# Scores of the last layer's attention in three rounded products over chunks of 256 keys

## The edit

Queries and keys of a group are now held as two parts each. ScalarE's copy out of bank 6 writes a rounded part, and VectorE subtracts this from the same bank and writes the rest. A unit's scores are then, for each of three chunks of 256 keys, three products: rounded query with rounded key, rest of the query with rounded key, rounded query with rest of the key. The rests take space that held the tokens, so the tokens are loaded from memory again at the attention's end, and the addition of the residual waits for them. Other buffers, slots and the moments of some weight loads move with it: the output weights and the fourth block of w_ada are loaded behind unit 47.

```diff
@@ -167,7 +167,7 @@
         RCL = ctx.enter_context(nc.sbuf_tensor("RCL", [128, 2048], FR))
-        ctx.enter_context(nc.sbuf_tensor("gap4", [128, 2048], F32))
+        RKL = ctx.enter_context(nc.sbuf_tensor("RKL", [128, 2048], FR))
         RWL2 = ctx.enter_context(nc.sbuf_tensor("RWL2", [128, 2048], FR))
@@ -288,7 +288,7 @@
 
-        two, eight, ten = [0, 1], [0, 1, 2, 3, 6, 9, 4, 5], [4, 2, 0, 1, 3, 11, 9, 6, 5, 10]
+        two, eight, ten = [0, 1], [0, 1, 2, 3, 6, 9, 4, 5], [4, 6, 0, 1, 3, 11, 9, 2, 5, 10]
 
@@ -301,7 +301,7 @@
                 if (nm, l, e, h) == ("gate", 1, 1, 0):
-                    ada_loads(1, [5], [6, 5])
+                    ada_loads(1, [5], [2, 5])
                 src = T[f"w_exp_{nm}_2"][l, e, h * 512:h * 512 + 512, :]
@@ -341,10 +341,9 @@
         add(("qup",), T["w_q_up_2"][0].rearrange("(c p) n -> p c n", p=128), (2, 1536), 1)
-        ada_loads(1, [3], [6, 5], (0,))
         for i in range(2):
             colchunk(("outo", i), T["w_out_odd_2"][0], i * 512, i * 512 + 512, two)
-        ada_loads(1, [3], [6, 5], (1,))
+        ada_loads(1, [3], [5, 2])
         ada_loads(1, [4], [3, 7])
@@ -846,7 +845,14 @@
             q = u["cell"] if u.get("row") is not None else u["q"]
-            if u.get("khl"):
+            if u.get("qs"):
+                (qh, ql), (kh, kl) = u["qs"], u["ks"]
+                for n in range(3):
+                    dst = PS[:, p0 + n // 2, 256 * (n % 2):256 * (n % 2) + 256]
+                    pe.matmul(dst, qh, kh[n], start=True, stop=False)
+                    pe.matmul(dst, ql, kh[n], start=False, stop=False)
+                    m = pe.matmul(dst, qh, kl[n], start=False, stop=True)
+            elif u.get("khl"):
                 at = 0
@@ -1168,6 +1174,7 @@
                 h, j = n // 4, n % 4
+                G.wait_ge(f"dx{j}", 4)
                 dst = XALL[:, j, 512 * h:512 * h + 512]
@@ -2934,16 +2941,27 @@
         rstd_mem("x1", 3)
-        cqT = AR[:, F0:F0 + 1024].rearrange("p (c t) -> p c t", c=2)
-        ckT = AR[:, F0 + 1024:F0 + 1792]
-        krn = AR[:, F0 + 1792:F0 + 1984].rearrange("p (j f) -> p j f", j=6)
-        TM = AR[:, F0 + 1984:F0 + 2496].rearrange("p (s j c f) -> p s j c f", s=2, j=4, c=2)
-        GRP = []
-        for i in range(2):
-            o_ = F0 + 9152 - 6656 * i
-            GRP.append((AR[0:96, o_:o_ + 2048].rearrange("p (h t) -> p h t", h=4),
-                        AR[0:96, o_ + 2048:o_ + 5120].rearrange("p (h t) -> p h t", h=4),
-                        AR[:, o_ + 5120:o_ + 6656].rearrange("p (j n) -> p j n", j=6)))
+        L0_ = F0 + 11776
+        cqT = AR[:, L0_:L0_ + 1024].rearrange("p (c t) -> p c t", c=2)
+        ckT = AR[:, L0_ + 1024:L0_ + 1792]
+        krn = AR[:, L0_ + 1792:L0_ + 1984].rearrange("p (j f) -> p j f", j=6)
+        TM = AR[:, L0_ + 1984:L0_ + 2496].rearrange("p (s j c f) -> p s j c f", s=2, j=4, c=2)
+
+        def heads4(a):
+            return a[0:96, :].rearrange("p (h t) -> p h t", h=4)
+
+        R12 = ROL + ROH
+        QHI = [[heads4(R12[n]) for n in (4 * i, 4 * i + 1)] for i in range(2)]
+        KHI = [[heads4(R12[n]) for n in (4 * i + 2, 4 * i + 3, 8 + i)] for i in range(2)]
+        QLO = [[heads4(a[:, 1024 * m:1024 * m + 1024]) for m in range(2)] for a in (RWH[0], RXL[0])]
+        KLO = [[heads4(a) for a in (RKL[:, 0:1024], RKL[:, 1024:2048], RCL[:, 1024:2048])],
+               [heads4(a) for a in (RXL[1][:, 0:1024], RXL[1][:, 1024:2048], RCL[:, 0:1024])]]
+        VGRP = [AR[:, F0 + o:F0 + o + 1536].rearrange("p (j n) -> p j n", j=6) for o in (14272, 10240)]
+
+        def turned_up(gi, k, lo):
+            j, isq = UP[gi][k]
+            sets = ((QLO if isq else KLO) if lo else (QHI if isq else KHI))[gi % 2]
+            return sets[j // 2][:, :, 128 * (j % 2):128 * (j % 2) + 128]
         gmt = AR[:, XN0 + 5760:XN0 + 6016]
@@ -3024,7 +3042,7 @@
             V.wait_ge("grid", "o")
-            V.wait_ge("full", "ada", 1, 1, 0)
+            V.wait_ge("full", "ada", 1, 2, 1)
             for i in range(2):
@@ -3148,7 +3166,7 @@
                     if j < 4:
-                        v.tensor_tensor(AR[:, F0:F0 + 1536].rearrange("p (c t) -> p c t", c=3)[:, :, 128 * j:128 * j + 128],
+                        v.tensor_tensor(AR[:, L0_:L0_ + 1536].rearrange("p (c t) -> p c t", c=3)[:, :, 128 * j:128 * j + 128],
                                         bank(2)[:, 0:384].rearrange("p (c t) -> p c t", c=3),
@@ -3191,7 +3209,7 @@
         STM += [(AR[:, o_:o_ + 512], AR[:, o_ + 512:o_ + 896], AR[:, o_ + 896:o_ + 1024], AR[:, o_ + 1024:o_ + 1056])
-                for o_ in (H0 + 3072, F0 + 2496)]
+                for o_ in (H0 + 3072, F0 + 10240)]
         UP = [[(0, False), (0, True), (1, False), (1, True), (2, False), (2, True), (3, False), (3, True), (4, False),
@@ -3251,8 +3269,7 @@
                 S.wait_ge("full", "ut", gi, k)
-                s.copy(GRP[gi % 2][0 if isq else 1][:, :, 128 * j:128 * j + 128],
-                       bank(S.bank_of(("ut", gi, k)))[0:96, :].rearrange("p (h t) -> p h t", h=4)).then_inc(*S.read("ut", gi, k))
+                s.copy(turned_up(gi, k, False), heads4(bank(S.bank_of(("ut", gi, k))))).then_inc(*S.up("uh", gi, k))
             if i < 10:
@@ -3278,6 +3295,12 @@
         def dve_up(gi, i):
+            if 0 <= i - LAG[gi] < 10:
+                k = i - LAG[gi]
+                grp_free(V, gi)
+                V.wait_ge("uh", gi, k)
+                v.tensor_tensor(turned_up(gi, k, True), heads4(bank(V.bank_of(("ut", gi, k)))),
+                                turned_up(gi, k, False).bitcast(F32), ALU.subtract).then_inc(*V.read("ut", gi, k))
             if 0 <= i - 1 < 10:
@@ -3325,8 +3348,10 @@
                 grp_free(G, gi)
+                if gi == 1:
+                    G.wait_ge("full", "ut", 0, 9)
                 G.wait_ge("read", "up", gi, k)
-                g.tensor_copy(GRP[gi % 2][2][:, j, :].rearrange("p (h f) -> p h f", h=4),
+                g.tensor_copy(VGRP[gi % 2][:, j, :].rearrange("p (h f) -> p h f", h=4),
                               A_.rearrange("p (h f) -> p h f", h=4)[:, :, 64:128]).then_inc(*G.up("upv", gi, j))
@@ -3365,11 +3390,14 @@
 
-            qTg, kTg, Vg = GRP[gi % 2]
+            Vg = VGRP[gi % 2]
             for hp in range(2):
                     for hh in (2 * hp, 2 * hp + 1):
-                        units.append(dict(q=qTg[:, hh, 128 * j:128 * j + 128], k=kTg[:, hh, :], nk=768, ready=ready,
+                        t_ = slice(128 * (j % 2), 128 * (j % 2) + 128)
+                        units.append(dict(q=None, nk=768, ready=ready,
+                                          qs=[a[gi % 2][j // 2][:, hh, t_] for a in (QHI, QLO)],
+                                          ks=[[a[gi % 2][m][:, hh, :] for m in range(3)] for a in (KHI, KLO)],
                                           vready=vready, v=lambda k, hh=hh, Vg=Vg: Vg[:, k, 64 * hh:64 * hh + 64],
@@ -3570,16 +3598,16 @@
                     Q.wait_ge("xw", 0)
+                if key == ("outo", 0):
+                    Q.wait_ge("full", "pv", "o", 47)
                 if key == ("ada", 1, 3, 0):
-                    for j in (4, 5):
-                        Q.wait_ge("full", "xT", j, 1)
-                    Q.wait_ge("sqx", 5)
-                if key == ("ada", 1, 3, 1):
                     Q.wait_ge("full", "pv", "o", 47)
                     Q.wait_ge("full", "pv", "o", 63)
+                    for j in range(4):
+                        sp.dma_start(X[:, j, :], T["x_rows"][128 * j:128 * j + 128, :]).then_inc(*Q.up(f"dx{j}", 4, by=16))
                 if slot == 11 and not no:
```

## The computation

```python
def mla_project(h, w_in, q_norm, w_q_up, kv_norm, w_kv_up, qk_norm):
    cq, ckv, kr = jnp.split(h @ w_in, [MLA_Q_RANK, MLA_Q_RANK + MLA_KV_RANK], axis=-1)
    q = (rmsnorm(cq, q_norm) @ w_q_up).reshape(bsz, t, MLA_HEADS, MLA_NOPE + MLA_ROPE)
    kv = (rmsnorm(ckv, kv_norm) @ w_kv_up).reshape(bsz, t, MLA_HEADS, MLA_NOPE + MLA_VDIM)
    ...
def mla_attend(qn, qr, kn, kr, v, scale):
    s = jnp.einsum('bqhd,bkhd->bhqk', qn, kn) + jnp.einsum('bqhr,bkr->bhqk', qr, kr)
    p = jax.nn.softmax(s.astype(jnp.float32) * scale, axis=-1).astype(v.dtype)
    return jnp.einsum('bhqk,bkhd->bqhd', p, v)
def odd_mixer(...):
    ...
    y_lat = o_l.reshape(bsz, t, MLA_OUT) @ w_out
# second_block, last layer:
x = x + m[:, :, 2] * y_lat
h_lat = modulate(rmsnorm(x, norm_ffn[i]), m[:, :, 3], m[:, :, 4])
x = x + m[:, :, 5] * ec_moe(h_lat, w_router[i], w_exp_gate[i], w_exp_up[i], w_exp_down[i])
```

## Where the time went without the edit

| | us |
|---|---|
| median of 3 runs | 2345.47 (2345.07 to 2347.0) |
| the profiled execution's own time | 2346.49 |
| span of its trace | 2344.4 |
| TensorE matmul busy | 2162.8 (92%) |
| VectorE busy | 972.9 (41%) |
| ScalarE busy | 608.8 (26%) |
| GpSimd busy | 252.6 (11%) |

### Its profile

One profiled execution on the slowest core, in us unless ns is written; L12 is line 12 of the kernel. 1 busy time (PEld: TensorE's weight loads), 2 busy tenths in 40 slices (PEclk: granted clock), 3 DMA queues, 4 the chain that ended last, 5 costly groups with the idle time before them and its releaser, 6 DMA issues.

```text
span 2344.4 us, 34964 instructions
## 1 busy us (share of the span) xinstructions
PE 2162.8 (92%) x14482; PEld 1255.2 (54%) x14482; DVE 972.9 (41%) x2397; ACT 608.8 (26%) x1293; POOL 252.6 (11%) x541
## 2 busy tenths in 40 slices
PE   5999989999888987999999999889999899999897
PEld 3896538996576953444444443556665333333332
DVE  4467655677875441222222223756652411111111
ACT  3244434335555230000000001455541200000000
POOL 0000000001133200000000000422221000000000
PEclk8999999999999998999999999999999999999999
DMA  8225611103000469999999999200034699999998
GB/s 281 90 73 180 242 50 55 55 19 126 1 1 2 145 255 387 399 401 391 392 400 395 390 401 330 81 1 1 1 109 172 253 418 421 420 421 420 421 420 326
DMA packets 109530, 547.89 MB, mean 234 GB/s; under 512 B 8095, under 2 KB 35503, under 8 KB 80446
## 3 DMA queue, kind: packets, MB, share of 16 engines
q1 hardware_dynamic: 102238, 523.12, 55.9%
q0 software_dynamic: 4864, 16.78, 3.1%
q10 hardware_dynamic: 2272, 5.77, 0.7%
HBM read 524.67 MB, written 20.97 MB: 233 GB/s over the span
## 4 chain that ended last, share of the span: by engine, by line
PE 77%; DMA 9%; DVE 7%; ACT 3%; issue 2%; POOL 1%; SPq 1%; DVEq 0%; ACTq 0%; POOLq 0%
PE PS L2612 15%; PE PS L2775 9%; PE PS L2625 7%; DMA AR<-in_w_exp_gate_dram 6%; PE PS L859 5%; PE PS L878 3%; PE PS L1080 3%; PE PS L1152 2%; PE PS L478 2%; PE PS L1992 2%; PE PS L1994 2%; PE PS L1993 2%; PE PS L2738 2%; DMA AR<-in_w_exp_down_dram 2%; PE PS L901 1%
## 5 line engine op out<-in xcount | busy, mean ns | idle before, releaser
L2775 PE MATMUL PS<-AR 128*64 128x512 f32 x1536 | 354.4, 612 | 26.1 <-DMA AR<-in_w_exp_gate_dram 16.8
L2612 PE MATMUL PS<-AR 128*64 128x512 f32 x1536 | 343.5, 599 | 3.0 <-DVE AR L2684 2.0
L2775 PEld LDWEIGHTS PS<-AR 128*64 128x64 f32 x1536 | 111.6, 140 | 241.7 <-issue 221.1
L2612 PEld LDWEIGHTS PS<-AR 128*64 128x64 f32 x1536 | 106.8, 138 | 215.0 <-issue 214.9
L859 PE MATMUL PS<-AR 96*128 96x512 f32 (+3 forms) x480 | 181.3, 495 | 3.6 <-POOL AR L836 1.9
L966 DVE TENSOR_REDUCE AR<-PS 128x1 f32<-128x768 f32 (+1 forms) x160 | 135.9, 849 | 102.1 <-PE PS L859 81.9
L2625 PE MATMUL PS<-AR 128*32 128x256 f32 x3072 | 175.7, 380 | 0.0
L921 ACT ACTIVATE AR<-PS,AR 128x768 f32<-128x768 f32 (+1 forms) x160 | 130.4, 815 | 53.8 <-DVE AR L971 24.5
L2625 PEld LDWEIGHTS PS<-AR 128*32 128x32 f32 x3072 | 94.9, 110 | 76.2 <-issue 15.4
L878 PE MATMUL PS<-AR 128*128 128x128 f32 x800 | 118.4, 278 | 14.3 <-DVE AR L1139 8.2
L859 PEld LDWEIGHTS PS<-AR 96*128 96x128 f32 (+1 forms) x480 | 82.1, 194 | 77.1 <-issue 74.8
(11 more groups left out here) (445 smaller groups left out, 3752.8 us busy)
## 6 DMA issues: line engine op xcount, KB each, us to landing
AR<-in_w_exp_gate_dram SPq DMA_DIRECT2D x64, 2048.0 KB, 17.7
AR<-in_w_exp_up_dram SPq DMA_DIRECT2D x64, 2048.0 KB, 18.3
AR<-in_w_exp_down_dram SPq DMA_DIRECT2D x63, 2048.0 KB, 17.2
AR<-in_w_ada_dram SPq DMA_DIRECT2D x30, 2048.0 KB, 8.8
AR<-in_w_in_dram SPq DMA_DIRECT2D x12, 1024.0 KB, 5.1
AR<-in_w_in_even_dram SPq DMA_DIRECT2D x9, 1024.0 KB, 5.4
AR<-in_w_out_dram SPq DMA_DIRECT2D x2, 2048.0 KB, 14.3
AR<-in_w_out_even_dram SPq DMA_DIRECT2D x4, 1024.0 KB, 12.6
```

The lines of the kernel that those rows point to most:

```text
L2612: t = pe.matmul(bank(b)[64 * q_:64 * q_ + 64, :], op, w[:, c, 512 * q_:512 * q_ + 512], start=(h == 0 and c == 0), stop=(h == 1 and c == 3 ...
L2775: m = pe.matmul(bank(b)[64 * q_:64 * q_ + 64, :], op, w[:, c, 512 * q_:512 * q_ + 512], start=(h == 0 and c == 0), stop=(h == 1 and c == 3 ...
```

## Measured

Change in run time: +1.1%.

| | before | changed |
|---|---|---|
| median, us | 2345.64 (2345.07 to 2347.0, 4 runs) | 2371.41 (2369.79 to 2372.33, 4 runs) |
| ratio to before, 95% interval | | 1.0109 (1.0097 to 1.0121) |
| profiled execution's own time, us | 2346.49 | 2371.86 |
| span of its trace, us | 2344.4 | 2370.2 |

The change makes the kernel 25.8 us slower. The head of the page of the changed kernel: busy time, its share of the span, and instructions.

The account below looks back on a forecast made before the run. TensorE was taken to bound the last 16 attention units, DMA transfers the last experts behind them. Gains of 5 and 7 us, 12 minus 3.5, left about 8.5 us: 2337 us expected, range 2326 to 2350.

Parts of the forecast that it names:

- Products started every 0.12 us, nine in 1.08 us: Scores of one unit in the last layer's attention: nine rounded products take 1.08 us, 0.2 to 0.4 us less per unit.
- The gain of the last 16 units: End of the last layer's attention, no projection left to weave in, TensorE sets the pace: about 5 us gained.
- What the subtraction costs in the woven steps: Other 48 units: VectorE's subtractions mostly eat TensorE's gain in steps with projections; about 24 lighter units still gain 7 us.
- The first group, 1 to 2 us: First group of the last attention: its ten subtractions stand ahead of the first scores and cost 1 to 2 us.
- The PSUM bank of a turned tile let go later, 2 us: Steps that carry projections: the turned tile's PSUM bank is let go 0.7 us later, costing 2 us in all.
- Second token load and moved weights: Attention's end: the 2 MB token load meets a DMA share of only 0.57; it and the later weight loads cost nothing.
- The way to the other side: VectorE becomes the limit wherever it subtracts: 30 times 0.6 us, 18 us against 12 gained, about 2352 us; slower given 0.12.

## Review

### Why the prediction was wrong

Main cause of the outcome: the 40 subtractions cost 35.4 us (2335.98 us without them, 2371.41 with them), and the rest of the change, nine products and moved loads, gained only 10 (2345.97 to 2335.98). They cost that much because each lies on a closed chain that every woven projection passes: turn on TensorE, copy on ScalarE, subtraction and normalisation on VectorE, rotation on GpSimd, next turn. At the end of a group of woven projections, where TensorE has the least other work, the last four turns had stood 5.54, 4.35 and 4.82 us apart and now stand 6.75, 6.85 and 6.26 us apart. That a delay on the chain costs this, with no more load on VectorE, is shown by a kernel without subtractions in which GpSimd, busy 11% of the span, did one 0.73 us operation of each projection twice: it took 2361.88 us, 25.9 more. The half clock of TensorE came with both; how much of the 25.9 us it made up, no run shows. In the changed kernel it is the smaller part: with added products that kept the clock at full, the three group ends took 92.4 us, against 99.5 as changed and 74.3 without the subtraction.

Point by point:

- **Products started every 0.12 us, nine in 1.08 us.** The spacing was right; nine take 1.15 to 1.17 us, since the first takes 0.20 to 0.22. The gain of the last 16 units was put at 5 us and was less: units 49 to 63 (a unit is one head and 128 queries) took 37.9 in place of 39.7 us, a pair 5.42 in place of 5.66. The scores of a unit got 0.1 to 0.2 us shorter (1.40 to 1.17 us, 1.29 to 1.15), but in every second unit this went into a new wait: the next transposes need the bank that ScalarE's copy of 0.91 us is still reading, and the shorter scores no longer cover it.
- **What the subtraction costs in the woven steps.** This is the step that failed. The prediction read that VectorE was busy 14.81 us of 20 and TensorE 17.96, and let the subtraction eat no more than the gain of the heavy steps. It put no loss there at all, beyond 1 to 2 us for the first group and 2 us for the bank. A busy share tells nothing of an operation's place in a chain. The trace before already showed TensorE's turns waiting for GpSimd (12.0 us in 9 waits between 1550 and 1740 us), which in turn waited for VectorE's normalisation. The subtraction entered this chain twice, with its own 0.69 us and with its wait for a turn and a copy. With the subtraction cut to a thirty-second of its size and its wait kept the kernel took 2355.35 us, with the full subtraction and no wait 2362.75 us, against 2335.98 with neither.
- **The first group, 1 to 2 us.** Too little: the attention's first unit came at 1533.8 us, and at 1530.6 without the subtractions, 3.2 us earlier.
- **The PSUM bank of a turned tile let go later, 2 us.** Borne out in size: in the changed kernel TensorE's idle time ahead of weighted sums that waited for the subtraction was 1.9 us in 3 waits. It grows to 13.7 us in 15 waits when the subtraction is moved behind the normalisation. That move made the group ends 14.7 us shorter together, but the kernel only 4.6 us.
- **The granted clock.** It was not in the sum at all. Between 1597 and 1769 us 34 us were recorded at 1.2 GHz against 6.8 before. The six half-speed stretches that the instructions show each began behind a wait of TensorE of 3.0 to 3.4 us for a turn; before, there were two, behind waits of 2.15 and 2.17 us, while another wait of 2.15 us there (turn at 1590.54) had full speed behind it. A weighted sum then takes 2.83 us in place of 1.46, and the next rounded product starts after 0.21 us in place of 0.12. With added products in the waits the clock stayed at full there; the three group ends took 7 us less and the kernel 2.6 us less, which is within the noise.
- **Second token load and moved weights.** Right: from the last unit to the end it took 567.8 us against 568.8 before.
- **The way to the other side.** The rival named was that VectorE becomes the limit wherever it subtracts, 18 us for 30 subtractions, 2352 us. Its sign came true, its price and its mechanism did not. Measured are 35 us for 40, about 0.9 us each, which is more than the operation's own 0.69; and VectorE did not become full: in a window in the later part of the third woven group it was busy 13.45 us of 20.

The Trainium skill, page "TensorE: Matmul & The Clock Gate", section "Part 1: The HAM clock gate", gives the clock gate two states, 1.2 GHz when TensorE is idle and 2.4 GHz when it is busy. The trace agrees: the same 24 products take 1.46 or 2.83 us, and the slow ones in the traces before and after stand behind waits of 2.15 us and more. The same page, section "Wait — 56ns, not 53.3ns?", gives N / 2.4 GHz plus 2.5 ns from one start to the next at full clock and N / 1.2 GHz at the lower; for 256 columns that is an estimate of 0.109 and 0.213 us. Measured are 0.12 and 0.21, so the low level agrees and the full one is a little slower here.

### What to carry to other kernels

Before adding an operation to an engine that has time, look whether what waits for this engine in turn feeds it: follow the chain of waits around once, from an instruction to its next occurrence. Inside such a circle an operation is paid in every round, however idle its engine is: here 40 operations of 0.73 us on GpSimd cost 25.9 us, and 40 of 0.69 us on VectorE that also waited for two other engines 35.4 us. Moving it within the program helps only if nothing else, here a PSUM bank shared with the weighted sums, is held longer by the move. And where a change makes TensorE's waits longer, look at the speed of the products behind them: here those behind waits of 3.0 to 3.4 us ran at half speed.

### What the runs showed of the hardware

- A granted clock at half speed was recorded about 7 to 10 us later than the instructions show it. In the changed kernel the slow weighted sums (2.83 us, one 2.62) start at 1590.85, 1603.87, 1666.43, 1679.55, 1741.84 and 1754.86 us, and the half-speed records at 1597.6, 1611.3, 1676.1, 1689.8, 1751.2 and 1761.4 us. In the record from 1611.3 to 1618.1 us units already took full-speed times again (3.58 and 1.84 us). The lengths of the instructions are the safer witness.
- A subtraction of 96x512 took 0.69 us with one input in PSUM and 0.68 us (median) with both in SBUF; reduced to 96x16 it took 0.17 us.
